# Rotary embedding in a hybrid decoder layer: the half-rotated copies made by matmuls instead of DMAs

### What does this kernel compute?

```python
def _rope(x, pos):
    half = QK_ROPE // 2
    ...
    cos = jnp.cos(ang)[None, :, None, :]
    sin = jnp.sin(ang)[None, :, None, :]
    x1, x2 = xf[..., :half], xf[..., half:]
    return jnp.concatenate([x1 * cos - x2 * sin, x1 * sin + x2 * cos], axis=-1).astype(x.dtype)

def _mla_qk(q_a, c_raw, kr_raw, pos, lw):
    q = (_rmsnorm(q_a, lw['q_a_norm']) @ lw['w_q_b']).reshape(b, s, MLA_HEADS, QK_NOPE + QK_ROPE)
    q_rope = _rope(q[..., QK_NOPE:], pos)
    ...
    k_rope = _rope(kr_raw[:, :, None, :], pos)[:, :, 0, :]
    return q_lat, q_rope, ckv, k_rope
```

### What was edited?

The SBUF-to-SBUF copies `turn_k` (six DMAs) and `turn_q` (eight DMAs) and their buffers are gone. The constant `rot` gets two more 128x128 matrices, which exchange the 32-row halves and put in the minus sign; the sine table loses its signs. TensorE multiplies the key tile by two of these matrices behind item 7 (four float32 matmuls of 128x260 into `px`), and each rotary query tile by one (two matmuls each; tiles 8 and 9 behind item 15, tiles 10 and 11 behind item 16). VectorE reads the result from PSUM in halves of 260 columns and writes the product with the table to `sq`; what follows is the same. The semaphores that count auxiliary steps get new numbers, and `w_uv` loads get a semaphore of their own.

```diff
@@ -106,8 +106,7 @@
 DOTTED, PAIRED = [0, 0, 4, 8, 8, 12, 16, 20], [2, 3, 5, 6, 7, 8]
 ITEM_QUADS = {NIN + k: 6 + n for n, k in enumerate((3, 4, 6, 7, 9, 10, 11, 13, 14, 16))}
 
-(X_DT, X_AC, X_ACT, X_CK, X_QL, X_SELF) = range(1, 7)
-TURN = ((0, 32), (32, 0), (64, 96), (96, 64))
+(X_KR, X_DT, X_AC, X_ACT, X_CK, X_RQ, X_QL, X_SELF) = (1, 2, 3, 4, 5, 6, 10, 11)
 ZT = {}
 XI = {}
 for _i, _it in enumerate(ITEMS[:NIN]):
...
@@ -148,7 +147,7 @@
     sinT = at("sinT", [P, TT], F, B_ + 5 * TB)
     r_q = at("r_q", [P, TT], F, B_ + 6 * TB)
     r_kv = at("r_kv", [P, TT], F, B_ + 7 * TB)
-    rot = at("rot", [P, 2, P], F, B_ + 8 * TB)
+    rot = at("rot", [P, 4, P], F, B_ + 8 * TB)
     dtw = at("dtw", [P, 6, 80], F, B_ + 9 * TB)
     sel = at("sel", [NB, GR, P], F, B_ + 10 * TB)
     cktok = at("cktok", [NB, KVR], F, B_ + 10 * TB + 1024)
...
@@ -415,23 +411,6 @@
                 at_ = (4 * g + j) * NPAGE + p
                 index = sp.value_load(ptab[0:1, at_:at_ + 1])
                 sp.dma_start(pages[s][:, j, :], a["cache"][bass.ds(index, 1)].rearrange("a p n -> p (a n)")).then_inc(s_pl[s], 16)
-
-        def turn_k():
-
-            sp.wait_ge(a_sq, KD)
-            sp.wait_ge(v_ev, UNIT0[6])
-            for to in (0, 64):
-                sp.dma_start(k_twice[to:to + 64, :], first[64:128, 5, :]).then_inc(s_uk, 16)
-            for to, of in TURN:
-                of = 64 + of % 64
-                sp.dma_start(k_turned[to:to + 32, :], first[of:of + 32, 5, :]).then_inc(s_uk, 16)
-
-        def turn_q(t):
-
-            sp.wait_ge(p_aux, X_DT)
-            sp.wait_ge(v_ev, UNIT0[15 + t])
-            for to, of in TURN:
-                sp.dma_start(q_turned[to:to + 32, 2 * t:2 * t + 2, :], q[of:of + 32, 8 + 2 * t:10 + 2 * t, :]).then_inc(s_qt[t], 16)
 
         sp.dma_start(cols, a["cols"]).then_inc(s_cols, 16)
         for k in range(KD):
...
@@ -454,10 +433,6 @@
                 load_item(i + 2)
             if i == 4:
                 sp.dma_start(w_ukT, a["w_ukT"]).then_inc(s_uk, 16)
-            if i == 7:
-                turn_k()
-            if i in (16, 17):
-                turn_q(i - 16)
             if i == 15:
                 sp.wait_ge(v_dt, 5)
                 sp.dma_start(ac_dram.rearrange("c h l -> (c h) l"), acT).then_inc(s_acd, 16)
...
@@ -520,7 +495,7 @@
         sp.wait_ge(s_acd, 16)
         sp.wait_ge(p_pn, 14)
         for k in range(2):
-            sp.dma_start(w_uv[k], a["w_uv"][k]).then_inc(s_qt[k], 16)
+            sp.dma_start(w_uv[k], a["w_uv"][k]).then_inc(s_kv[k], 16)
         sp.wait_ge(p_pn, 15)
         load_acb(0)
         sp.wait_ge(p_pn, 16)
...
@@ -706,7 +681,7 @@
 
         def uv_high(k):
 
-            act.wait_ge(s_qt[k], 80)
+            act.wait_ge(s_kv[k], 16)
             if k == 0:
                 act.wait_ge(p_pn, NSTEP - 1)
             else:
...
@@ -1121,17 +1096,27 @@
                 link(dve.scalar_tensor_tensor(w, w, 1.0 / c, s2, ALU.add, ALU.mult))
 
         def rope_k():
-            dve.wait_ge(s_rot, 64)
-            dve.wait_ge(s_uk, 112)
-            dve.tensor_tensor(sq[0], k_twice, cosT, ALU.mult)
-            link(dve.tensor_tensor(sq[1], k_turned, sinT, ALU.mult))
+            for h in range(2):
+                dve.wait_ge(p_aux, X_KR)
+                dve.wait_ge(s_rot, 64)
+                for src, tab, dst in ((px[:, h, 0:HALF], cosT, sq[0]), (px[:, 2 + h, 0:HALF], sinT, sq[1])):
+                    last = dve.tensor_tensor(dst[:, halves[h]], src, tab[:, halves[h]], ALU.mult)
+                    if (h, tab) != (1, sinT):
+                        link(last)
+            last.then_inc(v_aux, 1)
 
         def rope_k_sum():
+            dve.wait_ge(v_aux, X_KR)
             link(dve.tensor_tensor(kr, sq[0], sq[1], ALU.add))
 
         def rope_q(r):
-            dve.wait_ge(s_qt[r // 2], 64)
-            dve.tensor_tensor(sq[0], q_turned[:, r, :], sinT, ALU.mult)
+            dve.wait_ge(p_aux, X_RQ + r)
+            for h in range(2):
+                last = dve.tensor_tensor(sq[0][:, halves[h]], px[:, 2 * (r % 2) + h, 0:HALF], sinT[:, halves[h]], ALU.mult)
+                if h == 0:
+                    link(last)
+            last.then_inc(v_aux, 1)
+            dve.wait_ge(v_aux, X_RQ + r)
             link(dve.tensor_tensor(q[:, 8 + r, :], q[:, 8 + r, :], cosT, ALU.mult))
             dve.tensor_tensor(q[:, 8 + r, :], q[:, 8 + r, :], sq[0], ALU.add).then_inc(v_rq, 1)
             dve.wait_ge(v_rq, r + 1)
...
@@ -1900,8 +1885,15 @@
                 norm_total(1)
             if i == 6:
                 norm_total(2)
+            if i == 7:
+                pe.wait_ge(s_rot, 64)
+                pe.wait_ge(a_rt, 6)
+                for h in range(2):
+                    pe.matmul(px[:, h, 0:HALF], rot[:, T_E1, :], first[:, 5, halves[h]], start=True, stop=True)
+                    last = pe.matmul(px[:, 2 + h, 0:HALF], rot[:, T_RK, :], first[:, 5, halves[h]], start=True, stop=True)
+                last.then_inc(p_aux, 1)
             if i == 10:
-                pe.wait_ge(a_rt, 6)
+                pe.wait_ge(v_aux, X_KR)
                 for c in range(NCH):
                     pe.transpose(px[:, 0, SH * c:SH * c + SH], first[0:SH, 5, CH * c:CH * c + CH], cm[0:SH, M_ID, 0:SH])
                 pe.transpose(px[0:NB, 0, 64:80], first[0:SH, 5, NT:TT], cm[0:SH, M_ID, 0:SH]).then_inc(p_aux, 1)
...
@@ -1913,17 +1905,24 @@
                     last = pe.transpose(px[0:NB, 3, P * r:P * r + P], ckv[:, r, NT:TT], cm[:, M_ID, :])
                 last.then_inc(p_aux, 1)
             if i == 14:
-                pe.wait_ge(s_rot, 64)
                 pe.wait_ge(v_aux, X_ACT)
                 for g in range(2):
                     pe.matmul(px[:, 1, KVR * g:KVR * g + KVR], sel[:, g, :], cktok, start=True, stop=True)
                 pe.wait_ge(v_ev, UNIT0[14])
-                pe.wait_ge(s_uk, 112)
+                pe.wait_ge(s_uk, 16)
                 for g in range(2):
                     for j in range(4):
                         last = pe.matmul(px[32 * j:32 * j + 32, 0, KVR * g:KVR * g + KVR], q[:, 4 * g + j, TT - 32:TT],
                                          w_ukT[:, 4 * g + j, :], start=True, stop=True)
                 last.then_inc(p_aux, 1)
+            if i in (15, 16):
+                for r in (2 * (i - 15), 2 * (i - 15) + 1):
+                    pe.wait_ge(v_ev, UNIT0[14 + r // 2] + 2 * (r % 2) + 2)
+                    pe.wait_ge(v_aux, X_CK if r < 2 else X_RQ + r - 2)
+                    for h in range(2):
+                        last = pe.matmul(px[:, 2 * (r % 2) + h, 0:HALF], rot[:, T_RQ, :], q[:, 8 + r, halves[h]],
+                                         start=True, stop=True)
+                    last.then_inc(p_aux, 1)
             if i == 17:
                 pe.wait_ge(v_rq, 4)
                 for k in range(4):
...
@@ -2231,12 +2230,19 @@
     e0 = np.zeros((P, P), f)
     e0[np.arange(P) % 64, np.arange(P)] = 1
     e1 = np.roll(e0, 64, 0)
-    out["rot"] = np.stack([e0, e1], 1)
+    turn = np.zeros((64, 64), f)
+    turn[np.arange(32) + 32, np.arange(32)] = -1
+    turn[np.arange(32), np.arange(32) + 32] = 1
+    rq = np.zeros((P, P), f)
+    rq[:64, :64] = rq[64:, 64:] = turn
+    rk = np.zeros((P, P), f)
+    rk[64:, :64] = rk[64:, 64:] = turn
+    out["rot"] = np.stack([e0, e1, rq, rk], 1)
     pos = np.concatenate([np.arange(NT), np.full(NB, PAST)]).astype(f)
     inv = np.power(f(10000.0), -np.arange(32, dtype=f) / f(32))
     ang = (pos[None] * inv[:, None]).astype(f)
     out["cosT"] = np.tile(np.cos(ang), (4, 1)).astype(f)
-    out["sinT"] = np.tile(np.concatenate([-np.sin(ang), np.sin(ang)]), (2, 1)).astype(f)
+    out["sinT"] = np.tile(np.sin(ang), (4, 1)).astype(f)
     sel = np.zeros((NB, GR, P), f)
     for g in range(GR):
         for j in range(4):
```

More of the change, by code:

```diff
@@ L70 @@
 M_ID, M_ONE, M_TRI, M_MQ, M_ML = range(5)
-T_E0, T_E1 = range(2)
+T_E0, T_E1, T_RQ, T_RK = range(4)
 NORM_TILES = [8, 3, 2, 4, 4, 16]
@@ L164, in build @@
     first = at("first", [P, 6, TT], F, C_)
-    q_turned = at("q_turned", [P, 4, TT], F, C_ + 2 * TB)
     qn_hi = at("qn_hi", [P, 3, TT], R, C_ + 6 * TB)
@@ L171, in build @@
     xraw = at("xraw", [P, KD, TT], F, D_)
-    k_twice = at("k_twice", [P, TT], F, D_)
-    k_turned = at("k_turned", [P, TT], F, D_ + TB)
     sqb = at("sqb", [P, 4, TT], F, D_ + 8 * TB)
@@ L281, in build @@
     s_wl = [sem(f"w_loaded{s}") for s in range(4)]
-    s_uk = sem("w_ukT_and_k_rope_turned")
+    s_uk = sem("w_ukT_loaded")
     s_pt = sem("page_table_loaded")
@@ L295, in build @@
     s_ukl = [sem(f"w_uk_loaded{s}") for s in range(2)]
-    s_qt = [sem(f"q_rope_turned_then_w_uv_loaded{s}") for s in range(2)]
+    s_kv = [sem(f"w_uv_loaded{s}") for s in range(2)]
     a_xhi, a_whi, a_sq, a_rt = sem("xw_hi_done"), sem("w_hi_done"), sem("squares_done"), sem("roots_done")
```

### What does the profiler show before the change?

One profiled execution on the slowest core, in us unless ns is written; L12 is line 12 of the kernel. 1 busy time (PEld: TensorE's weight loads), 2 busy tenths in 40 slices (PEclk: granted clock), 3 DMA queues, 4 the chain that ended last, 5 costly groups with the idle time before them and its releaser, 6 DMA issues.

```text
span 507.6 us, 12860 instructions
## 1 busy us (share of the span) xinstructions
PE 494.5 (97%) x5006; PEld 440.9 (87%) x5006; DVE 348.8 (69%) x761; ACT 294.0 (58%) x616; POOL 80.1 (16%) x100
## 2 busy tenths in 40 slices
PE   8999999989999999999999999999999999999996
PEld 7999999989999999999999765666676699999994
DVE  4843768693757566555433598699997899996642
ACT  6643412234356375654625985689896879664532
POOL 1321000010001010000000132244454301101520
PEclk9999999999999999999999999999999999999999
DMA  8643323469798998989986251748544777899712
GB/s 256 246 161 113 84 62 105 131 170 357 249 337 299 308 293 277 345 265 334 290 300 197 40 152 45 240 101 130 135 103 184 215 246 241 274 275 391 239 58 84
DMA packets 58974, 105.72 MB, mean 208 GB/s; under 512 B 7721, under 2 KB 27858, under 8 KB 58786
## 3 DMA queue, kind: packets, MB, share of 16 engines
q1 hardware_dynamic: 58914, 104.90, 65.5%
HBM read 95.62 MB, written 7.76 MB: 204 GB/s over the span
## 4 chain that ended last, share of the span: by engine, by line
PE 79%; DVE 9%; ACT 5%; issue 3%; DMA 2%; SPq 1%; DVEq 0%; ACTq 0%
PE pm L1756 17%; PE pm L1757 17%; PE pm L1758 17%; PE px L1854 3%; PE px L2040 3%; PE pm L2027 3%; PE px L1879 3%; PE pm L2059 3%; DVE w_lo L1075 2%; DVE u L1157 1%; PE px L2003 1%; PE pm L2006 1%; PE pm L2051 1%; PE px L2042 1%; ACT w_hi L642 1%
## 5 line engine op out<-in xcount | busy, mean ns | idle before, releaser
L1756 PE MATMUL pm<-xw_hi,w_lo 128*128 128x260 f32 x544 | 157.5, 290 | 0.7 <-DVE xw_lo L1230 0.7
L1757 PE MATMUL pm<-xw_lo,w_hi 128*128 128x260 f32 x544 | 153.9, 283 | 0.0
L1758 PE MATMUL pm<-xw_hi,w_hi 128*128 128x260 f32 x544 | 153.7, 283 | 0.0
L642 ACT ACTIVATE w_hi<-w_raw 128x1024 fp32r<-128x1024 f32 (+1 forms) x70 | 72.4, 1038 | 77.9 <-PE pm L1758 65.3
L1075 DVE TENSOR_TENSOR w_lo<-w_raw,w_hi 128x1024 fp32r<-128x1024 f32 (+1 forms) x70 | 86.0, 1235 | 36.2 <-ACT w_hi L642 36.2
L1756 PEld LDWEIGHTS pm<-xw_hi,w_lo 128*128 128x128 f32 x544 | 102.5, 188 | 2.9 <-DVE xw_lo L1230 0.9
L1757 PEld LDWEIGHTS pm<-xw_lo,w_hi 128*128 128x128 f32 x544 | 102.4, 188 | 0.1
L1758 PEld LDWEIGHTS pm<-xw_hi,w_hi 128*128 128x128 f32 x544 | 102.4, 188 | 0.0
L1756 PE MATMUL pm<-mix_hi,w_lo 128*128 128x260 f32 x224 | 63.8, 285 | 0.1
L1758 PE MATMUL pm<-mix_hi,w_hi 128*128 128x260 f32 x224 | 63.3, 283 | 0.0
L1756 PEld LDWEIGHTS pm<-mix_hi,w_lo 128*128 128x128 f32 x224 | 42.2, 188 | 0.6 <-DVE mixlo_a L1469 0.3
(11 more groups left out here) (309 smaller groups left out, 1059.1 us busy)
## 6 DMA issues: line engine op xcount, KB each, us to landing
page<-in_cache SPq DMA_DIRECT2D x128, 288.0 KB, 4.2
w_raw<-in_w_in SPq DMA_DIRECT2D x32, 512.0 KB, 5.3
w_raw<-in_w_out SPq DMA_DIRECT2D x32, 512.0 KB, 5.2
dec<-ac_dram SPq DMA_DIRECT2D x16, 256.0 KB, 10.2
hring<-in_ssm_state SPq DMA_DIRECT2D x8, 512.0 KB, 7.9
o_ssms<-hring SPq DMA_DIRECT2D x8, 512.0 KB, 6.7
w_raw<-in_w_qb SPq DMA_DIRECT2D x6, 384.0 KB, 3.0
xraw<-in_xT SPq DMA_DIRECT2D x8, 260.0 KB, 4.9
```

The lines of the kernel that those rows point to most:

```text
L642: act.activation(w_hi[s][:, 0:n], w_raw[s][:, 0:n], ACT.Copy).then_inc(a_whi, 1)
L1756: pe.matmul(out, wl, xh, start=start, stop=False)
L1757: pe.matmul(out, wh, xl, start=False, stop=False)
L1758: return pe.matmul(out, wh, xh, start=False, stop=stop)
```

### How fast was the old version?

| | |
|---|---|
| median of 3 runs | 509.82 us |
| the profiled execution | 509.45 us, its span 507.6 us |
| TensorE matmuls (PE) busy | 494.5 us, 97% of the span |
| VectorE (DVE) | 348.8 us, 69% |
| ScalarE (ACT) | 294.0 us, 58% |
| GpSimd (POOL) | 80.1 us, 16% |
| DMA queue of SyncE | 104.90 MB, 65.5% of 16 engines' span |
| granted TensorE clock | 1.0 throughout |
| PE's share of the chain that ended last | 79% |

### Faster or slower?

Run time went up by 0.59%.

| | before | after |
|---|---|---|
| median | 509.82 us (509.34 to 511.57, 5 runs) | 512.47 us (512.33 to 513.39, 5 runs) |
| the profiled execution, its span | 509.45, 507.6 us | 512.47, 510.7 us |
| PE busy | 494.5 us | 499.2 us |
| wait of PE for the last rotated query tile | 1.7 us | none |

The ratio of the times is 1.0059, with a 95% interval of 1.0046 to 1.0073: 3.0 us slower (0.0059 x 509.8), with 2.3 to 3.7 us in the interval. The two medians in the table are 2.65 us apart; over all 24 launches on record of the changed kernel (512.21 to 514.21 us) the median is 513.13 us.

The account below looks back on a forecast made before the run. TensorE, busy for 97% of the span, was taken to set the pace: +5.2 us of new matmuls less the 1.7 us wait gives +3.5 us, so 513.3 us, slower by 0.7%; range 511.3 to 514.8 us.

Parts of the forecast that it names:

- The main cause: Behind items 7, 15 and 16, twelve float32 matmuls enter TensorE's full stream, unhidden: +5.2 us; TensorE never waited for the DMAs.
- The vanished wait: TensorE's 1.7 us wait for the last rotated query tile goes, as TensorE comes 3.5 us later: -1.7 us.
- VectorE's longer rotation: Each query tile takes VectorE some 2.35 us instead of about 2.1, making VectorE only about 1.1 us later at the wait.
- Nothing gives it back: Behind this stage all engines follow TensorE's items, so the net +3.5 us stays to the end.
- The rival: New matmuls run at the projection's 0.12 us step, 24 records cost 2.9 us: 511.0 us; chance of within 0.5%: 0.22.

### Why was the prediction right, and where it was off?

- **The main cause** is the forecast one. TensorE never waited for the copies: with them left out, and nothing in their place, the kernel took 509.33 us beside 510.16 us (ratio 0.9989, 0.9974 to 1.0004), so they cost at most 1.3 us and perhaps nothing. In their place TensorE got twelve float32 matmuls of 128x260 in a stretch where it has no gap. They cost 5.3 us (three blocks of 1.75, 1.76 and 1.76 us by the starts of their neighbours; 5.2 us was forecast from a norm total of the same shape). Issued twice each, a block of eight took 3.52 us, and the kernel grew by a further 5.9 us. 512.47 us was measured where 513.3 us was forecast, 3.0 us slower by the ratio for 3.5 us. That the trace comes within 0.2 us of the forecast sum is in part luck: the matmuls cost 0.1 us more than forecast and the wait was worth 0.2 us more.
- **The vanished wait.** TensorE used to stand still until VectorE had rotated the last query tile. The forecast took the listed 1.7 us off. Read by starts, 2.02 us passed from the last projection matmul (110.85 us) to the transposes (112.87 us) in place of 0.12 us, so it was worth 1.9 us. With that tile's rotation left out of the kernel before, the wait went and the kernel took 2.1 us less (ratio 0.9959; 1.7 us at the last sums of the output in the trace), so it lay on the path to the end. After the change the wait is gone as forecast, but narrowly: VectorE is done at 115.90 us and TensorE asks at 116.16 us.
- **VectorE's longer rotation** was forecast at 2.35 us for a tile and took 2.39 us. It was to delay VectorE's last result by 1.1 us; that result moved from 112.81 to 115.90 us, and less the 1.7 us that the key's block had already added this is 1.4 us. It stayed off the path by the 0.26 us just named.
- **Nothing gives it back: right for the stream, too absolute for the mean.** In the traces the net delay is 5.3 - 1.9 = 3.4 us by the sum; 3.3 us stand at the transposes behind item 17 and 3.3 us at the last sums of the output. But the step missed a second price of the wait. In two traces of kernels with the wait (with only the key's copies replaced, and with all copies left out) the granted clock fell to half soon behind it: 15 projection steps took 0.217 us each instead of 0.119 us, 1.5 us lost. A mean clock of 0.995 or under was recorded in 22 of 67 launches of kernels with the wait and in none of 57 without. The kernel before, with the wait filled by four matmuls that nobody reads, became 1.0 us faster (ratio 0.9981, 0.9969 to 0.9993); about 0.4 us of that is the launches at the lower clock, the rest is not explained. The change fills the wait too, and this can account for a measured cost below the 3.4 us of the sum: on average the changed kernel took 513.12 us (24 launches) and the kernel before 510.20 us (45 launches), 2.9 us less, but 509.87 us in its 32 launches with a mean clock above 0.995, 3.2 us less. These launches weren't all taken side by side.
- **The two parts don't add up in time.** With only the key's copies replaced by matmuls the kernel took 1.0 us more than before, with only the queries' 0.3 us more, by their ratios (1.0020 and 1.0005), together 1.3 us, while the whole change costs 3.0 us. In the traces the parts are 1.6 and 1.5 us and add up to 3.1. The half clock explains little of the missing 1.7 us: taking only launches with a mean clock above 0.995 on both sides, the parts cost 0.85 and 0.67 us on average, together 1.5 us. The intervals (0.2 to 1.9 us, and -0.5 to 1.0 us) are wide beside such parts, so scatter may be the reason; what it is stays open.
- **The rival** of the forecast let the new matmuls run at the 0.12 us step of the projection and so gave 511.0 us. Their records came 0.22 us apart, and that time lies under every run of the changed kernel.

In these traces the clock behind the wait is at half or at full: apart from the step or two in which it turns, the projection steps are 0.217 or 0.119 us. The Trainium skill, "TensorE: Matmul & The Clock Gate", section "Part 1: The HAM clock gate (the "warmup" mystery)", says that the clock has these two levels (1.2 and 2.4 GHz), that it follows how busy TensorE has been, and that where it turns differs from run to run. The traces agree with the two levels, and in one of them half clock came behind a stretch in which TensorE was busy for 0.83 of 2.00 us. It did not come every time: a mean clock of 0.995 or under stands for only a third of the launches with the wait.

### What carries over to other kernels?

Before moving data work from DMA queues to TensorE, look for gaps in its stream: in the stretch without gaps here, every matmul added its full start-to-start distance (0.44 us), read from neighbours of the same shape and type, not from its duration. A wait of the engine that sets the pace can absorb such work, up to its own length: place it directly ahead of the wait (the key's block, 57 us into the kernel, left the wait behind item 17 as it was), and check in the trace that what ends the wait doesn't move with it. Look at the mean clock of each launch before reading differences of a microsecond.

### What did the runs show of the hardware that was not expected?

- A wait of TensorE of 1.6 us, with 0.9 us of transposes and small matmuls behind it, was followed in two traces by about 3.3 us at half the granted clock (0.50 from 117 to 119 us in one), at a cost of about 1.5 us, nearly the length of the wait again; after the same wait a third trace kept full clock. A mean clock as low as in those two (0.995 or under) stands for 22 of 67 launches with the wait and for none of the 12 with the wait filled by matmuls that nobody reads.
- Adding 1.75 us of TensorE work to the kernel before made it faster: 509.22 us beside 510.16 us. The clock accounts for about 0.4 us of it, the rest is open.
- A float32 matmul of 128x260 leaves two records 0.22 us apart and costs 0.44 us in the stream; one of the split projection, of the same shape, costs 0.12 us. A projection product of three such matmuls (0.36 us) is thus cheaper than one float32 matmul.
